# Which queue issues the four shifted-piece transfers of a scan round

## Chip, cores and metric

The kernel runs on one core of one Trainium2 chip. The metric is the device time of one execution in microseconds, as the median of several runs.

## What is computed

The reference is a two-layer backbone over 256 context and 256 latent tokens of width 1024, in float32. Each layer has three token mixers in parallel (a bidirectional diagonal state-space layer, grouped-query attention, neighbourhood attention), a gated merge, and a mixture of 16 experts with two chosen for each token. The change touches only the state-space mixer, and of it only the readout:

```python
def s5_bidirectional(u_ctx, u_lat, ...):
    ...
    _, states = lax.associative_scan(_recurrence_combine, (a, bu), axis=1)
    ...
    y = jnp.einsum('blgp,ghp->blgh', states, cm).real
    ...
    y_lat = (readout(st_f[:, n_ctx:], 0) + readout(st_b[:, :n_lat], 1)
             + dsk * u_lat.astype(f32)).astype(u_lat.dtype)
```

There are 32 groups (`SSM_GROUPS`) of 16 channels, each with 64 complex states in each direction.

## The kernel before, in words

**Chunks and rounds.** The 512 tokens are cut into 64 chunks of 8 steps (`STEP`). Within a chunk the output is a product of the 8 x 16 inputs of a group with a 128 x 128 matrix, which depends only on the lag between two steps, plus what the state at the chunk's start contributes. The scan loop has `NQ` = 8 rounds of `GQ` = 4 groups and a ninth pass that closes it, in both layers, so 16 rounds in all.

**A round q.** TensorE forms the lag products of the four groups in `turn_ps` (16 x 2 matmuls). ScalarE copies the forward half into the strip `zs` (L1288), and VectorE adds the backward half and the skip term (`readout_rows`, L1534 to L1538) and raises `zd_done`. `zs` has for each group one row of lags for each of its 16 channels. The 128 x 128 matrix of a group is made of it by a DMA with an overlapping source pattern, `lag_rows(g)`: each of 128 destination rows is a piece of 128 numbers of `zs`, shifted by one step against its neighbour. These are the shifted pieces of this text: four transfers of 64 KB from on-chip memory to on-chip memory, one for each group, into `tm[:, q % 2, g]`. All four add 16 to the semaphore `tm_in`.

**Who waits for a piece.** In round q + 1 TensorE needs `tm_in` at 64 times the rounds done before it can start the 48 matmuls into `out_ps` (the products of pieces). ScalarE waits for the same count ahead of its copy L1288, and VectorE ahead of L1534, since both overwrite `zs`. `tm` has two buffers, so from round 2 on an issuer also waits for `y_full`, the end of the products of round q - 2.

**Beside it.** In each round TensorE also does a projection or two (`qa`, `kn`, `qn`, `vn` jobs), one block of the modulation, a rotary product and a mean square, so that it isn't idle while a round's strip is made. Their weights come from HBM through a ring of `RING` = 6 slots of 1 MB. SyncE issues the loads: `next_slots` waits on `slot_used` for each load and issues it (L542), and `used_before_round` computes how many may be issued ahead of round q's pieces without waiting for something of that round. Between those groups of loads SyncE waits on `zd_done` and `y_full` and issues the pieces of groups 2 and 3 (`ON_SP` = 2, L576). ScalarE issues those of groups 0 and 1 (L1293), right behind its copy, and then goes on with the square root L1151, the squares and the copies of finished projections.

**Behind the loop.** SyncE waits for `y_free`, loads the attention bias (L547) and the turned-back `yt` (L582), and attention begins.

Of the kernel before, what the change touches and what calls it, by code (L numbers as in the profile page):

```python
# [40 lines left out]
GQ = 4  # L41
NQ = NGRP // GQ
# [84 lines left out]
def projections(l):  # L127

    return ([(l, "qa", m) for m in range(KW)] + [(l, "ka"), (l, "va")] + [(l, "kn", m) for m in range(2)] +
            [(l, "vn", m) for m in range(KW)] + [(l, "kn", m) for m in range(2, KW)] +  # L130
            [(l, "qn", m) for m in range(KW)])
# [6 lines left out]
def in_loop(fill, q):  # L138

    return fill[IN_LOOP:IN_LOOP + 2] if q == 0 else fill[IN_LOOP + 1 + q:IN_LOOP + 2 + q]  # L140
# [59 lines left out]
def used_before_round(l):  # L200

    fill, counts, done, q = projections(l), [], 0, 0
    for job, _ in slot_steps(l):
        while q <= NQ and (job[1:] in [("mr", n, 0) for n in [MOD1 + q]] or job[1] == "gate" or
                           job in in_loop(fill, q) or (job[0] == l + 1 and job[2] in next_mod(l, q))):
            counts.append(done)
            q += 1
        done += RELEASE[l].get(job, 0)
    return counts

ON_SP = 2

def tile_jobs():
# [63 lines left out]
def backbone(nc, xT, wpack, misc, ssm, dskip, rpb, const, outT):  # L279
    ctx = ExitStack()  # L280
    with ctx:
# [78 lines left out]
        tm, a2 = cut(a2, [2, GQ, P])  # L360
# [76 lines left out]
        y_full, y_free = sem("y_full"), sem("y_free")  # L437
        trig_in, trig_out = sem("trig_in"), sem("trig_out")
        cp_other = sem("cp_other")
        pow_done, cp_done, zd_done, tm_in = sem("pow_done"), sem("cp_done"), sem("zd_done"), sem("tm_in")  # L440
# [24 lines left out]
        def lag_rows(g):  # L465

            v = zs[32 * g:32 * g + GRP, 0:P]
            (step, n), (one, m) = v.ap
            return bass.AP(tensor=v.tensor, offset=v.offset, ap=[[step, n], [GRP, STEP], [one, m]])
# [65 lines left out]
        @block.sync  # L535
        def _(sp):
            sp.dma_start(con[:], const_dram).then_inc(const_in, 16)
            sp.dma_start(mis[:], misc.rearrange("l p n -> p l n")).then_inc(const_in, 16)
            sp.dma_start(x[:], xT.rearrange("(k p) n -> p k n", p=P)).then_inc(const_in, 16)
            def load(dst, arrived, n):  # L540
                src = wpack[n].rearrange("p (k n) -> p k n", k=dst.shape[1]) if len(dst.shape) == 3 else wpack[n] if isinstance(n, int) else wpack[bass.ds(n, 1)].rearrange("a p n -> (a p) n")
                sp.dma_start(dst, src).then_inc(arrived, 16)  # L542

            def load_bias(l, r):

                line = (l * GRID_H + r) * HEADS * GRID_H
                sp.dma_start(  # L547
                    bias[(r % 2) * GRID_W:(r % 2 + 1) * GRID_W, r // 2].rearrange("p h r c -> p (h r) c"),
                    bass.AP(tensor=rpb.tensor, offset=line * GRID_W * RPB_PAD + GRID_W - 1,
                            ap=[[RPB_PAD - 1, GRID_W], [GRID_W * RPB_PAD, HEADS * GRID_H], [1, GRID_W]]))\  # L550
                    .then_inc(bias_in, 16)

            for l in range(LAYERS):
                first, n_static, base = FIRST[l], N_STATIC[l], USED[l]
                if l:

                    sp.wait_ge(down_full[l - 1], before(sp, NEXP - SHELVES) * 2)
                for n in range(RING):
                    load(ring[:, n, :], slot_in[n], first + n)
                at = RING  # L560

                def next_slots(to):
                    for n in range(at, to):
                        sp.wait_ge(slot_used, base + n - RING + 1)
                        load(ring[:, n % RING, :], slot_in[n % RING], first + n)
                    return to

                for q, used in enumerate(used_before_round(l)):
                    at = next_slots(min(used + RING, n_static))
                    if q == NQ:  # L570
                        break
                    sp.wait_ge(zd_done, 2 * (l * NQ + q + 1))
                    if q >= 2:
                        sp.wait_ge(y_full, l * NQ + q - 1)
                    for g in range(GQ - ON_SP, GQ):
                        sp.dma_start(tm[:, q % 2, g], lag_rows(g)).then_inc(tm_in, 16)  # L576
                sp.wait_ge(y_free, (l + 1) * NQ)
                for r in range(GRID_H):
                    load_bias(l, r)
                sp.wait_ge(y_out, 16 * (l + 1))  # L580
                for t in range(KW):
                    sp.dma_start(yt[:, t].rearrange("p (j c) -> p j c", j=STEP),  # L582
                                 y_dram[:, t].rearrange("j p c -> p j c")).then_inc(y_in, 16)
                next_slots(n_static)
                for o in range(2):
                    sp.wait_ge(out_free[o], (l + 1) * KW)
                sp.wait_ge(glu_done, (l + 1) * KW)
                for n in range(RING):
                    load(twin[n], twin_in[n], first + n_static + RING + n)
                for n in range(N_EARLY[l]):  # L590
                    load(rest_of[l][n], rest_in[n], first + n_static + 2 * RING + n)
                for n in range(RING):

                    held = (n_static - 1 - n) // RING * RING + n
                    sp.wait_ge(slot_used, base + held + 1)
                    load(ring[:, n, :], slot_in[n], first + n_static + n)
                wait_full(sp, (l, "wo", KD - 1))
                for n in range(N_EARLY[l], N_READY[l]):
                    load(rest_of[l][n], rest_in[n], first + n_static + 2 * RING + n)
                if N_READY[l] < RING:  # L600
                    sp.wait_ge(spread_out, 16 * n_spread[l])
                    sp.wait_ge(hrow_ready[l], 2)
                    for n in range(N_READY[l], RING):
                        load(rest_of[l][n], rest_in[n], first + n_static + 2 * RING + n)
                sp.wait_ge(route_done, l + 1)
                for e in range(SHELVES, NEXP):
                    last = before(sp, e - 1 if e == NEXP - 1 else e - SHELVES + 1)
                    for n in range(RING):
                        if n == 0:
                            sp.wait_ge(gu_full[l], last * GU_STEPS[l])  # L610
                        if n == 4:
                            sp.wait_ge(down_full[l], last * DOWN_STEPS[l])
                        load(shelf_slots(l, e)[n], shelf_in(l, e, n)[0], first + n_static + e * RING + n)
            for m in range(KD):
                sp.wait_ge(fin_done, m + 1)
                sp.dma_start(outT[m * P:(m + 1) * P, :], h[:, m, CTX:]).then_inc(stored, 16)
            sp.wait_ge(stored, 16 * KD)
# [517 lines left out]
        def _(act):  # L1135
# [106 lines left out]
            for l in range(LAYERS):  # L1242
# [39 lines left out]
                for q in range(NQ + 1):  # L1282

                    if q < NQ:
                        if q:
                            act.wait_ge(tm_in, 16 * GQ * (l * NQ + q))
                        act.wait_ge(z_full[0], l * NQ + q + 1)
                        nc.scalar.copy(zs[:, (STEP - 1) * GRP:], turn_ps[:, 0, 0:P]).then_inc(z_free[0], 1)  # L1288
                        act.wait_ge(zd_done, 2 * (l * NQ + q + 1))
                        if q >= 2:  # L1290
                            act.wait_ge(y_full, l * NQ + q - 1)
                        for g in range(GQ - ON_SP):
                            act.dma_start(tm[:, q % 2, g], lag_rows(g)).then_inc(tm_in, 16)  # L1293
                    if q == NQ:
                        for n in next_mod(l, q):
                            copy_rows(l + 1, n)
                    if q < NQ:
                        for n in next_mod(l, q):
                            copy_rows(l + 1, n)
                    if q <= KW:  # L1300
                        root((l, "qk_ms", q), c0 if q < KW else 0)
                        if q < KW:
                            head_squares(l, q + 1, c0)
                    for job in in_loop(fill, q):
                        copy_projection(job, c0)
                    if q < NQ:
                        copy_rows(l, MOD1 + q)
# [888 lines left out]
```

## Time and profile before

| | us |
|---|---|
| three timed runs | 1848.09, 1860.11, 1860.85 |
| median | 1860.11 |
| the profiled execution, its own time | 1845.37 |
| its span, first to last instruction | 1843.6 |

The profile shows one execution, with busy time of each engine, waits, and the DMA queues with their packets. TensorE is busy for 1677.1 us of the span, VectorE for 703.8, ScalarE for 412.7 and GpSimd for 293.1. The first scan loop lies between 175 and 300 us of the span, the second between 1226 and 1339. In rows, PE is TensorE, DVE VectorE, ACT ScalarE, POOL GpSimd, and SPq and ACTq are the issuing queues of SyncE and ScalarE.

### The profile page before, as it was taken

What the parts mean: (1) busy time and instruction counts of PE and PEld (TensorE: products, weight loads), DVE (VectorE), ACT (ScalarE), POOL (GpSimd) and SP (SyncE); (2) the same over time, 40 slices, a digit from 0 to 9 for tenths busy, and PEclk for the clock granted to TensorE, in tenths of its full rate; (3) what the DMA queues carried; (4) which work ended last, traced back from release to release, by engine and by line L of the source; (5) the groups of instructions that cost most, each with busy time, mean ns of one, the idle gap of its engine ahead of it and who ended that gap; (6) DMA issues with size and microseconds to landing.
All of it is one profiled execution on the core that took longest, in us unless ns stands there. A gap on an engine that the chain in (4) does not pass through costs nothing.

```text
span 1843.6 us, 28760 instructions
## 1 busy us (share of the span) xinstructions
PE 1677.1 (91%) x11470; PEld 1017.1 (55%) x11470; DVE 703.8 (38%) x1564; ACT 412.7 (22%) x866; POOL 293.1 (16%) x263
## 2 busy tenths in 40 slices
PE   5999998899999999999988988999889999996697
PEld 2467555554444443555555556667547887453354
DVE  4678854731111113211101068597673111421133
ACT  4011114540000002222222250111053001331133
POOL 0004433750000001200000110045373000000000
PEclk9999989999999999999999988998799999998899
DMA  9411569149112243698999523125662346899991
GB/s 392 131 47 43 185 247 285 43 146 333 69 69 91 113 164 135 238 389 339 387 395 391 203 96 114 46 79 201 234 105 90 139 161 260 344 400 411 410 360 53
DMA packets 107338, 384.12 MB, mean 208 GB/s; under 512 B 40992, under 2 KB 60704, under 8 KB 68064
## 3 DMA queue, kind: packets, MB, share of 16 engines
q1 hardware_dynamic: 85360, 335.43, 48.6%
q0 software_dynamic: 4272, 30.67, 4.8%
q10 hardware_dynamic: 17600, 16.49, 3.1%
q8 instruction: 81, 1.33, 0.3%
q14 instruction: 25, 0.20, 0.0%
HBM read 363.16 MB, written 31.98 MB: 214 GB/s over the span
## 4 chain that ended last, share of the span: by engine, by line
PE 66%; DMA 9%; DVE 8%; SPq 7%; POOL 4%; issue 3%; ACT 2%; ACTq 0%; POOLq 0%; DVEq 0%
PE tile_ps L623 56%; SPq L542 6%; PE out_ps L623 4%; PE turn_ps L623 4%; DMA arena<-sorted_in 4%; POOL arena L2017 3%; DMA vn<-in_wpack 2%; DMA ring<-in_wpack 2%; PE turn_ps L948 1%; DVE arena L1881 1%; DMA arena<-in_rpb 1%; DMA x<-in_xT 1%; PE tile_ps L842 0%; DVE smx L1863 0%; ACT h L1395 0%
## 5 line engine op out<-in xcount | busy, mean ns | idle before, releaser
L623 PE MATMUL tile_ps<-h,ring 128*128 128x512 f32 (+1 forms) x1312 | 476.7, 518 | 5.1 <-ACT h L1158 5.0
L623 PEld LDWEIGHTS tile_ps<-h,ring 128*128 128x128 f32 x1312 | 254.0, 195 | 211.4 <-issue 195.2
L623 PE MATMUL tile_ps<-arena,ring 128*128 128x512 f32 (+1 forms) x704 | 235.3, 486 | 2.7 <-issue 2.7
L623 PE MATMUL tile_ps<-arena 128*32 128x256 f32 (+3 forms) x1872 | 192.9, 398 | 15.3 <-ACT arena L1380 4.9
L623 PEld LDWEIGHTS tile_ps<-arena,ring 128*128 128x128 f32 x704 | 133.6, 190 | 96.6 <-issue 87.6
L623 PEld LDWEIGHTS tile_ps<-arena 128*32 128x32 f32 (+2 forms) x1872 | 110.4, 131 | 57.7 <-issue 33.5
L2017 POOL TENSOR_SCALAR arena<-arena,smx 128x512 f32<-128x512 f32 (+1 forms) x96 | 128.6, 1357 | 64.9 <-DVE smx L1869 64.7
L623 PE MATMUL tile_ps<-ring,arena 128*32 128x256 f32 (+2 forms) x1008 | 94.3, 421 | 16.2 <-DMA ring<-in_wpack 11.5
L1353 ACT ACTIVATE arena<-tile_ps 128x512 f32<-128x512 f32 (+1 forms) x56 | 27.4, 490 | 347.3 <-PE tile_ps L623 347.3
L1902 DVE TENSOR_TENSOR arena<-tile_ps,arena 128x512 f32<-128x512 f32 (+1 forms) x32 | 17.9, 558 | 212.1 <-PE tile_ps L623 212.1
L623 PE MATMUL out_ps<-arena 64*128 64x64 f32 (+1 forms) x968 | 83.1, 328 | 8.0 <-issue 8.0
L623 PE MATMUL tile_ps<-qn,arena 128*64 128x256 f32 (+1 forms) x272 | 65.9, 398 | 13.4 <-DMA vn<-in_wpack 13.4
L623 PEld LDWEIGHTS tile_ps<-ring,arena 128*32 128x32 f32 (+1 forms) x1008 | 49.8, 123 | 50.8 <-issue 33.2
L1718 DVE TENSOR_TENSOR arena<-tile_ps,arena 64x256 f32<-64x256 f32 x24 | 10.0, 417 | 175.7 <-ACT arena L1228 175.7
L623 PEld LDWEIGHTS out_ps<-arena 64*128 64x128 f32 (+1 forms) x968 | 69.1, 209 | 11.9 <-issue 11.9
L1999 POOL TENSOR_TENSOR arena<-arena 128x576 f32<-128x576 f32 x16 | 20.2, 1264 | 345.6 <-PE tile_ps L623 212.2
L1980 POOL TENSOR_SCALAR h<-h,amuls,mods 128x256 f32<-128x256 f32 x12 | 12.1, 1014 | 389.8 <-DVE h L1592 353.2
L623 PE MATMUL turn_ps<-arena 64*32 64x128 f32 (+2 forms) x904 | 63.1, 330 | 9.1 <-POOL arena L2007 2.8
L1322 ACT ACTIVATE arena<-tile_ps,smx 128x512 f32<-128x512 f32 (+1 forms) x96 | 58.6, 616 | 56.7 <-DVE smx L1863 56.4
L623 PE MATMUL tile_ps<-ring,h 128*128 128x256 f32 (+1 forms) x384 | 70.4, 345 | 0.0
L948 PE MATMUL turn_ps<-con,arena 128*128 128x128 f32 x320 | 52.2, 289 | 17.0 <-DVE arena L1873 8.9
L623 PEld LDWEIGHTS tile_ps<-ring,h 128*128 128x128 f32 x384 | 62.9, 191 | 6.5
(317 smaller groups left out, 2333.4 us busy)
## 6 DMA issues: line engine op xcount, KB each, us to landing
ring<-in_wpack SPq DMA_DIRECT2D x176, 1024.0 KB, 8.9
arena<-in_wpack SPq DMA_DIRECT2D x64, 1024.0 KB, 16.0
h<-in_wpack SPq DMA_DIRECT2D x15, 1024.0 KB, 22.7
qa<-in_wpack SPq DMA_DIRECT2D x12, 1024.0 KB, 8.3
qn<-in_wpack SPq DMA_DIRECT2D x12, 1024.0 KB, 12.2
kn<-in_wpack SPq DMA_DIRECT2D x12, 1024.0 KB, 14.6
vn<-in_wpack SPq DMA_DIRECT2D x12, 1024.0 KB, 16.6
sorted_out<-arena ACTq DMA_DIRECT2D x44, 128.0 KB, 7.7
```

The source lines that it names most:

```text
L542: sp.dma_start(dst, src).then_inc(arrived, 16)
L623: return nc.tensor.matmul(out, lhsT, rhs, start=start, stop=stop)
L948: ins = nc.tensor.transpose(turn_ps[:, half, t * P:(t + 1) * P], probs[:, N % (LAG + 1), half, t * P:(t + 1) * P], c("ident"))
L1322: A(probs[:, N % (LAG + 1), half, 0:nk], bank((l, "sc", n, half))[:, 0:nk], ACT.Exp, bias=smx[:, 0, at:at + 1], accum_out=smx[:, 1, at:at ...
L1353: free(job, A(sig[:, n % 2, c0:], bank(job)[:, c0:], ACT.Sigmoid))
L1718: TT(hid1, tile_ps[0:2 * BS1, 0, 0:256], hid1, ALU.mult).then_inc(hid_done[l], 1)
L1881: link(TT(b, b, spread(c("far_cols"), 1, 2 * GRID_H), ALU.add))
L1902: free(job, TT(v, bank(job)[:, c0:], s, ALU.mult))
L1980: pool.tensor_scalar(v, v, amuls[:, nn // 2, which, k, 1:2], mods[:, nn // 2, 3 * which, k, 1:2], ALU.mult, ALU.add).then_inc(h_odd, 1)
L1999: link(TT(o0, pv[0], cv[0], ALU.mult))
L2017: pool.tensor_scalar(v, v, smx[:, 2, at:at + 1], None, ALU.mult).then_inc(prob_done, 1)
```

## The change

ScalarE issues all four pieces of a round. SyncE's loop loses its two waits and its two transfers in each round, and only loads weights. The semaphore counts stay as they are.

```diff
--- before.py
+++ after.py
@@ -207,9 +207,6 @@
             q += 1
         done += RELEASE[l].get(job, 0)
     return counts
-
-
-ON_SP = 2
 
 
 def tile_jobs():
@@ -565,15 +562,8 @@
                         load(ring[:, n % RING, :], slot_in[n % RING], first + n)
                     return to
 
-                for q, used in enumerate(used_before_round(l)):
+                for used in used_before_round(l):
                     at = next_slots(min(used + RING, n_static))
-                    if q == NQ:
-                        break
-                    sp.wait_ge(zd_done, 2 * (l * NQ + q + 1))
-                    if q >= 2:
-                        sp.wait_ge(y_full, l * NQ + q - 1)
-                    for g in range(GQ - ON_SP, GQ):
-                        sp.dma_start(tm[:, q % 2, g], lag_rows(g)).then_inc(tm_in, 16)
                 sp.wait_ge(y_free, (l + 1) * NQ)
                 for r in range(GRID_H):
                     load_bias(l, r)
@@ -1289,7 +1279,7 @@
                         act.wait_ge(zd_done, 2 * (l * NQ + q + 1))
                         if q >= 2:
                             act.wait_ge(y_full, l * NQ + q - 1)
-                        for g in range(GQ - ON_SP):
+                        for g in range(GQ):
                             act.dma_start(tm[:, q % 2, g], lag_rows(g)).then_inc(tm_in, 16)
                     if q == NQ:
                         for n in next_mod(l, q):
```

SyncE's instructions from the first weight load on, before. `ring` is the weight ring, `arena<-arena` is a shifted piece:

```order
L542 DMA ring<-in_wpack 128x2048 x20
L576 DMA arena<-arena 128x1x128 x2
L542 DMA ring<-in_wpack 128x2048 x4
L576 DMA arena<-arena 128x1x128 x2
L542 DMA ring<-in_wpack 128x2048
L576 DMA arena<-arena 128x1x128 x2
L542 DMA ring<-in_wpack 128x2048 x4
L576 DMA arena<-arena 128x1x128 x2
L542 DMA ring<-in_wpack 128x2048
```

And with the change:

```order
L539 DMA ring<-in_wpack 128x2048 x46
L544 DMA arena<-in_rpb 64x32x64 x4
L572 DMA arena<-y_scratch 128x8x64 x4
L539 DMA ring<-in_wpack 128x2048 x20
```

The pieces are gone from the list, and the 46 loads of layer 0 stand in one row, each behind its own slot alone.

ScalarE's instructions in rounds 1 and 2 of layer 0, before, from the copy of modulation rows on. `arena<-turn_ps` is the copy L1288 into `zs`, `rstd` the root, `mrow` the copy of modulation rows:

```order
L1141 COPY mrow<-tile_ps 128x512
L1288 COPY arena<-turn_ps 128x128
L1293 DMA arena<-arena 128x1x128 x2
L1151 ACTIVATE rstd<-tile_ps,con 128x512
L1209 ACTIVATE qsq<-qa 128x512
L1181 ACTIVATE qn<-tile_ps 128x512
L1141 COPY mrow<-tile_ps 128x512
L1288 COPY arena<-turn_ps 128x128
L1293 DMA arena<-arena 128x1x128 x2
```

And with the change:

```order
L1131 COPY mrow<-tile_ps 128x512
L1278 COPY arena<-turn_ps 128x128
L1283 DMA arena<-arena 128x1x128 x4
L1141 ACTIVATE rstd<-tile_ps,con 128x512
L1199 ACTIVATE qsq<-qa 128x512
L1171 ACTIVATE qn<-tile_ps 128x512
L1131 COPY mrow<-tile_ps 128x512
L1278 COPY arena<-turn_ps 128x128
L1283 DMA arena<-arena 128x1x128 x4
```

Each round has four transfers in place of two, at the same place, ahead of the root.

## Rows read from the trace of the kernel before

**Rows 1.** page, part 4, the chain that ended last, share by engine
```profile
PE 66%; DMA 9%; DVE 8%; SPq 7%; POOL 4%; issue 3%; ACT 2%; ACTq 0%; POOLq 0%; DVEq 0%
```

**Rows 2.** time line of SyncE, layer 0: start, us, queue line operation
```profile
181.18 11.70 SPq L542 DMA_DIRECT2D ring<-in_wpack  x4
...
251.63 2.06 SPq L542 DMA_DIRECT2D ring<-in_wpack  x4
253.93 1.20 SPq L576 DMA_DIRECT2D arena<-arena  x2
258.80 5.89 SPq L542 DMA_DIRECT2D ring<-in_wpack  x4
```

**Rows 3.** summary of L576, SyncE, all: issue ns min/median/max, then landing us
```profile
L576 SPq DMA_DIRECT2D arena<-arena x32: 550/599/1481, 179.6 to 1329.8; - x32
...
DMA to landing us min/median/max: 2.3/2.8/12.4
```

**Rows 4.** chain of waits, layer 0, scan loop: start, us, what
```profile
238.52 2.86 PE out_ps L623 x48
...
265.37 1.67 issue
...
287.39 7.63 DMA ring<-in_wpack
...
296.13 2.88 PE out_ps L623 x48
```

**Rows 5.** chain of waits, layer 1, scan loop
```profile
1256.22 4.68 PE out_ps L623 x48
...
1283.82 1.20 issue
...
1309.12 5.10 issue
1314.23 5.38 PE out_ps L623 x48
...
1333.87 3.98 PE out_ps L623 x48
```

**Rows 6.** DMA queues, 260 to 262 us: packets, MB, share of 16 engines
```profile
q1 hardware_dynamic: 109, 0.77, 92.9%
q10 hardware_dynamic: 109, 0.05, 8.5%
```

**Rows 7.** DMA queues, 1305.4 to 1310.8 us
```profile
q10 hardware_dynamic: 288, 0.13, 8.3%
```

**Rows 8.** summary of L542, SyncE's load issued at 253.0: landing us
```profile
DMA to landing us min/median/max: 13.4/13.4/13.4
```

**Rows 9.** summary of L576, SyncE, 253 to 268 us: landing us
```profile
DMA to landing us min/median/max: 9.5/11.0/12.4
```

**Rows 10.** DMA queues, 258 to 265.8 us
```profile
q10 hardware_dynamic: 288, 0.13, 5.9%
```

**Rows 11.** DMA queues, 265.8 to 271.1 us
```profile
q1 hardware_dynamic: 315, 2.22, 102.0%
```

**Rows 12.** DMA queues, 1283.1 to 1286.4 us
```profile
q1 hardware_dynamic: 173, 0.95, 75.3%
```

**Rows 13.** DMA queues, 1254.2 to 1256.4 us
```profile
q1 hardware_dynamic: 31, 0.17, 18.8%
```

**Rows 14.** summary of L1293, ScalarE, 1329 to 1340 us: issue ns, landing us
```profile
L1293 ACTq DMA_DIRECT2D arena<-arena x2: 565/566/567, 1329.2 to 1330.1; - x2
...
DMA to landing us min/median/max: 2.8/3.2/3.6
```

**Rows 15.** time line of SyncE, layer 1, round 7
```profile
1331.18 1.19 SPq L542 DMA_DIRECT2D ring<-in_wpack  x2
```

**Rows 16.** DMA queues, 234.7 to 237.7 us
```profile
q1 hardware_dynamic: 97, 0.55, 46.8%
```

**Rows 17.** time line of ScalarE, layer 0, round 2, with the idle time ahead
```profile
212.98 0.69 ACT L1151 ACTIVATE rstd<-tile_ps,con 128x512 f32<-128x512 f32 x1 [4.87 <-PE tile_ps L623]
```

## The prediction, made blind

> **What bounds the kernel now.** I read the page first. TensorE is on the chain of work that ended last for 66% of the 1843.6 us span, DMA for 9%, and ScalarE for 2% [rows 1]. So an edit to who issues small transfers costs time only where TensorE stands still for them. The time line of SyncE in the first scan loop then gives each round's rhythm: four weight loads of 1 MB, two shifted pieces, more weight loads [rows 2]. The summary by source line shows the pieces themselves. SyncE issues 32 of them at a median of 599 ns [rows 3]; ScalarE issues the other 32. From issue to landing a piece of SyncE's takes between 2.3 and 12.4 us, median 2.8 [rows 3]. All four pieces of a round count on one semaphore, so the landing that a line shows is the time at which that semaphore passed its count, not the fate of one piece.
>
> A round's pieces are read by TensorE's products of the next round, some 12 us later. In a round with no weights in flight the 2.8 us are far inside that. Where 4 MB of weights were issued just ahead, they are not. The chain of waits shows three such places. In round 5 of layer 0 TensorE stands 1.67 us, until 267.03 [rows 4]. In layer 1 it stands 1.20 us, until 1285.01 (round 3), and 5.10 us, until 1314.23 (round 5) [rows 5]. So the question is not what ScalarE spends on issuing, it is when the fourth piece lands beside the weights.
>
> The DMA queues, cut into short stretches, tell how they share. Queue q1 is SyncE's and q10 is ScalarE's. Between 260 and 262 us, with weights and pieces both pending, each of them started 109 packets [rows 6]. Layer 1 repeats it: q10's two pieces make 288 packets, and they take the whole of 1305.4 to 1310.8, that is 5.4 us [rows 7]. So the queues take turns packet by packet, and two pieces (288 packets) need 5.3 to 5.4 us as long as q1 holds weights. A weight packet is the long one, so a piece pays for the weight packets between its own.
>
> **What the change does to it, term by term.** Today two pieces go by q10 in turns with the weights, and at the same time two stand in q1 behind the fourth load and pass in a burst once it is through. With the change 576 packets stand in one queue and take turns with weights two at a time as long: not 5.4 us but 10.7, unless the weights run out first.
>
> Layer 0, round 5. The fourth load is issued at 253.0 and lands 13.4 us later, at 266.4 [rows 8]. SyncE's second piece, issued at 254.5, lands 12.4 us later, at 266.9 [rows 9], 0.5 us behind the load. q10's 288 packets are all between 258 and 265.8 [rows 10]. SyncE issues four more loads from 258.80 [rows 2], so q1 is full well past 265.8: 2.22 MB pass in the next 5.3 us [rows 11]. Another 288 packets end 5.3 us later, at 271.1, and with 0.5 us for the semaphore at 271.6, which is 4.6 us after 266.96. That counts from q10's last packet, at 265.8. At 54 packets a microsecond 288 need only 5.3 of those 7.8 us, so the rest is the tail of a slow engine. Without the tail the pieces take 10.7 us from 258, end at 268.9 and land at 269.4, 2.4 us later than now. A piece counts once its slowest engine is through, so I take 4.0, nearer the end with the tail (2.4 to 4.6).
>
> Layer 1, round 5. From 1310.8 [rows 7] another 5.4 us end at 1316.2, plus 0.5 is 1316.7 against 1314.2: 2.5 us. It would be 2.0 if q1 ran dry just before, and 3.4 with a slow engine's tail as in layer 0.
>
> Layer 1, round 3. After 1283.1 only 0.95 MB of weights are left [rows 12], some 116 packets, which at 54 a microsecond per queue is 2.2 us. The rest of the pieces then pass alone, about 0.4 us. That ends at 1285.7, with 0.5 at 1286.2, against 1285.0: 1.2 us (1.0 to 2.0).
>
> Layer 1, round 1. After 1254.2 there are 31 packets left in q1 [rows 13], so the end is near 1256.4 and the landing near 1256.9. TensorE's products begin at 1256.2 today [rows 5]. 0.7 us (0 to 1.3).
>
> Layer 0, round 7. The next load goes out at 287.39 [rows 4], 2 us behind the pieces. The third and fourth piece leave ScalarE 1.2 us later than now (two issues of 0.6 us), so they meet that load's packets, need 5.3 us from about 290, and land at 295.8. The products start at 296.13 [rows 4], so this is covered by a hair, and with one slow engine it is 3 us late. 1.0 us (0 to 3.2).
>
> Layer 1, round 7. ScalarE issues its second piece at 1330.1 and it lands 3.6 us later, at 1333.7 [rows 14]. The products begin at 1333.87 [rows 5]. There is no slack here at all. The fourth piece is issued 1.2 us later (1331.3), so it lands at 1334.9 at best, and it meets the loads that SyncE issues from 1331.18 [rows 15]. 1.8 us (0.5 to 3.6).
>
> The other ten rounds have no four loads just ahead of their pieces, or much time behind them. Layer 0 round 3 is the nearest: q10 is idle after 234.7 and 0.55 MB of weights are left there, which puts the landing near 237.5 [rows 16]. The next round's products begin at 238.52 [rows 4]. Zero.
>
> ScalarE's own time. ScalarE's pieces take 565 to 567 ns to issue where weights are not in the way [rows 14], SyncE's 599. 32 more at 0.6 us are 19 us, 1.2 in each round. In the round at 212.98 ScalarE waits 4.87 us for TensorE after its pieces [rows 17], and the other rounds look alike, so TensorE's projections and column products hide it. The exceptions are the rounds just behind the loop's start, where ScalarE goes straight on to a square root. There VectorE's reciprocal starts up to 1.2 us later, but TensorE is in the projections behind it and waits for neither. I cost it at nothing. If that cover were gone it would be 1.2 us in each of 16 rounds, 19 us. It is the upper bound of this term. The lower bound is zero, since ScalarE is handed work and relieved of none.
>
> What SyncE gains. A load no longer stands behind a piece. The four loads at 181.18 come right behind two pieces [rows 2], and may go out sooner, by those issues and the wait ahead of them. Nothing waits for them there. One load of that loop is on the chain, that of 287.39 [rows 4], and it goes out with its slot, behind no piece. So the gain is nothing.
>
> The sum is 4.0 + 2.5 + 1.2 + 0.7 + 1.0 + 1.8 = 11.2 us, with 5.9 from the low ends and 18.1 from the high ones.
>
> The Trainium skill bears on two of these places. "DMA: Bandwidth & Descriptors", section "Queues, rings and completion order", says that a DMA engine goes round its queues packet by packet and gives some 9 to 17 descriptors as a typical packet. The trace agrees with the turns but not with that size for these pieces, as 109 to 109 is one for one. By turns of that size a piece's eight packets on an engine would pass in one turn, and the change would bring time, which is the second rival below. The same page, section "Issuing engines are not separate DMA queues", says that starting DMAs from several engines saves only issue time. By that the change would cost nothing but ScalarE's issues, the first rival.
>
> **The rivals.** First, the order does not matter: the same bytes pass the same 16 engines, and the last piece lands when it did. For it: today's last landing is that of the load ahead plus 0.5 us, and SyncE's burst costs q1 little. Against it: a piece in a queue with 31 others gets every second packet only, whatever the total is. It gives 0 to 2 us, 1847.
>
> Second, faster. Today the last to land are SyncE's pieces behind the fourth load: in layer 1 q10 is done at 1310.8 while TensorE waits until 1314.2. If ScalarE's queue took several packets for each of q1's, or if the start of its packets were what is slow (none begins before 258, 4 us after the issue at 253.93), all four would be through where two are now. Layer 1 round 5 would gain 3.4 - 0.5 = 2.9 us, round 3 about 1.2, layer 0 round 5 about 0.6: 4.7 us in all, 1841. It decides from more than two packets in a turn. Against it stands 109 to 109.
>
> Third, slower by more. The same 48 products take 5.38 us behind the 5.10 us stand [rows 5] and 2.88 at 296.13 [rows 4]. If the new stands (layer 0 round 7, layer 1 rounds 1, 3 and 7) each bring such a slow stretch, which is 2.5 us for the products and, in proportion, some 2 for the column products and modulation behind them, three more are 14 us: 1845 + 11 + 14 = 1870. For it: what stands ahead of that slow stretch is a wait of just this kind. Against it: round 1 of layer 1 is slow already, with 4.68 us for its 48 [rows 5], and round 7 with 3.98.
>
> **How the numbers follow.** My forecast 0.55, order does not matter 0.2, faster 0.1, slower by more 0.15. The profiled execution took 1845.4 us, 1.8 above its span, so 1857 by the sum. The three timed runs are 1848.1, 1860.1 and 1860.9, so the median lies 15 us above the profiled one with no change at all. As the base for a median I take 1857, midway between the median of the three (1860.1) and that of all four (1854.1), and get 1868. The range goes from the fastest base with a small cost, 1850, to the slowest with the third rival cut short, 1882. About 1% (18.6 us) is what a measurement tells from no change. My forecast is inside it, and so is the first rival. Slower by over 1% needs the third rival or the high ends, 0.17. Faster by over 1% needs a base that moved, since no case here brings it, 0.04.
>
> **What would show it.** In the changed profile q10 should hold 576 packets in each round, twice as long beside weights (10.7 us in round 5 of layer 1), and every 2 us with as many packets of q1 as of q10. The stand ahead of the products of pieces should be near 5.7 us in layer 0 round 5 and near 7.6 in layer 1 round 5, with new ones of about 1 us in layer 1 round 7. ScalarE's root should still wait for TensorE. It would be wrong if those stands shrank, if q10 got more packets than q1, or if ScalarE's issues showed up ahead of a TensorE wait.

## The result and the profile after

| | before | after |
|---|---|---|
| median of the timed runs, us | 1851.25 (6 runs) | 1870.76 (6 runs) |
| lowest to highest, us | 1846.06 to 1860.85 | 1866.75 to 1874.49 |
| the profiled execution, us | 1845.37 | 1871.07 |
| its span, us | 1843.6 | 1869.4 |

The ratio is 1.0099, with a 95% interval of 1.0064 to 1.0135. That is 18 us slower (12 to 25). The interval doesn't hold 1, so the cost is real, though it is only 1%. The two profiled executions are 25.8 us apart, more than the 18, as the profiled one of before lies 5.9 us below its median. What follows explains those 25.8 us. A "stand" is TensorE's wait ahead of the products of pieces.

The page of the changed kernel, part 3 (queue: packets, MB, share of 16 engines) and a line of part 5 (operation, count | busy, mean ns | idle before it, what ended it):

```profile
q1 hardware_dynamic: 80752, 333.33, 47.5%
...
q10 hardware_dynamic: 22208, 18.59, 3.7%
...
L613 PE MATMUL out_ps<-arena 64*128 64x64 f32 (+1 forms) x968 | 87.9, 340 | 24.1 <-issue 24.1
```

L613 is L623 of before. Before, q1 had 85360 packets and q10 17600. So 4608 changed queue, which is 32 pieces of 144. The products of pieces are where TensorE stands: 24.1 us of idle time ahead of them, against 8.0 before.

The chain of waits of the changed kernel, first scan loop (start, us, what):

```profile
240.82 1.39 issue
242.21 3.15 PE out_ps L613 x48
...
259.50 10.89 DMA ring<-in_wpack
...
272.10 6.92 issue
279.02 5.38 PE out_ps L613 x48
...
308.37 2.39 issue
310.76 3.42 PE out_ps L613 x48
```

Against [rows 4]: the stand ahead of the products of round 5 is 6.92 us, not 1.67. Round 3 has a new one of 1.39 us and round 7 one of 2.39. "DMA ring" at 259.50 is the time from the issue of a weight load to its landing; TensorE itself waits only at its end, for 1.79 us. The profile of before has no such wait there.

The same view, second scan loop:

```profile
1267.47 4.17 PE out_ps L613 x48
...
1295.09 3.52 issue
1298.62 5.39 PE out_ps L613 x48
...
1324.28 9.84 issue
1334.12 5.39 PE out_ps L613 x48
...
1346.66 5.31 PE out_ps L613 x48
1351.98 5.43 PE tile_ps L613 x24
...
1359.18 3.78 PE out_ps L613 x48
```

Against [rows 5]: 3.52 us for 1.20 in round 3, 9.84 for 5.10 in round 5, nothing in rounds 1 and 7. There is a second difference. The products of round 3 take 5.39 us where they took 3.06, and those of round 6 take 5.31 where they took 2.86. The lines of the kernel before, with those of round 5 of layer 0 ahead of them:

```profile
267.03 5.38 PE out_ps L623 x48
...
1285.01 3.06 PE out_ps L623 x48
...
1326.33 2.86 PE out_ps L623 x48
```

From the start of each loop to its end, layer 0 is 11.2 us longer and layer 1 13.8. In layer 0 nearly all of it is the standing just listed (1.39 + 5.25 + 2.39 + 1.79 = 10.8). In layer 1 it is 2.3 + 4.7 of new standing, and the rest, 6.8, is the same work done slower. The windows of the changed kernel show how (stretch, length, PE busy, PEld, DVE, ACT, POOL, PEclk, DMA share, GB/s):

```profile
1324.30:1334.10 9.80, 0.00 (x0) 0.01 (x1) 3.24 (x10) 0.04 (x1) 0.00 (x0) 0.62 0.79 307
1334.10:1346.60 12.50, 11.79 (x105) 8.28 (x105) 6.57 (x12) 0.81 (x2) 4.23 (x3) 0.50 0.33 82
1346.60:1359.00 12.40, 11.61 (x87) 8.43 (x80) 3.32 (x12) 0.85 (x2) 0.00 (x0) 0.56 0.59 191
```

and this one of the kernel before, from the products of round 6 to past those of round 7:

```profile
1326.00:1339.00 13.00, 11.23 (x155) 9.21 (x139) 5.19 (x17) 0.85 (x2) 0.00 (x0) 0.86 0.85 311
```

TensorE does nothing for 9.8 us. Then the granted clock is 0.50, the lower of the two levels, for the next 12.5 us, and 0.56 in the 12.4 after. Before, it was back at full speed by round 6, with 0.86 in its window. So in layer 1 the change is paid for twice: once in the stands, once in slower work behind them. In layer 0 it isn't: the products of round 5 take 5.38 us behind the stand of 6.92 us and took the same 5.38 behind the one of 1.67. The slow stretch was there behind the short stand already, and the longer one added nothing to it.

Outside the loops the two executions differ by 0.8 us in all: 4.0 slower ahead of the first loop, 3.9 faster between the two, 0.7 slower behind the second. Nothing that the change touches runs ahead of the first loop. Single executions of the kernel before were between 1839 and 1872 us over the study, so these parts are left as scatter.

The queues, each a piece of the trace of the changed kernel. From 268 to 270 us, with weights and pieces pending:

```profile
q1 hardware_dynamic: 104, 0.77, 94.1%
q10 hardware_dynamic: 105, 0.05, 8.8%
```

Round 5 of layer 1. ScalarE issues from 1317.37. From 1319.4 to 1321.3:

```profile
q10 hardware_dynamic: 1, 0.00, 0.1%
```

and from 1321.3 to 1333.5:

```profile
q1 hardware_dynamic: 554, 4.00, 80.6%
q10 hardware_dynamic: 575, 0.26, 7.9%
```

That is the forecast picture: one for one, 576 packets behind each other. It takes 12.2 us, and 3.9 pass before the first. The first 10 us of it, from 1321.3 to 1331.3, and a part of the end, from 1332 to 1332.6:

```profile
q10 hardware_dynamic: 498, 0.23, 8.4%
```

```profile
q10 hardware_dynamic: 15, 0.01, 3.3%
```

That is 50 packets a microsecond at first. At the end 0.6 us would pass some 30 packets at that rate, and 15 pass. Most engines are through, and some are not. The last five come by 1333.5.

ScalarE's side, time line (start, us, operation; in brackets idle time ahead):

```profile
212.55 2.50 ACTq L1283 DMA_DIRECT2D arena<-arena  x4
216.97 0.69 ACT L1141 ACTIVATE rstd<-tile_ps,con 128x512 f32<-128x512 f32 x1 [4.87 <-PE tile_ps L613]
...
1298.55 0.27 ACT L1278 COPY arena<-turn_ps 128x128 f32<-128x128 f32 x1 [4.63 <-DMA arena<-arena]
```

Four issues take 2.5 us. The root behind them still waits 4.87 us for TensorE, to the digit what [rows 17] has.

### The profile page after: what moved, and what is told of

Same layout as the page of the kernel before. It is cut to its first block, busy times and chain, and to the rows that moved or that the text cites. A ratio compares the mean times of both kernels' runs of the same rounds, so it can differ in the third digit from the quotient of the medians.

```text
span 1869.4 us, 28748 instructions
## 1 busy us (share of the span) xinstructions
PE 1685.3 (90%) x11470; PEld 1025.4 (55%) x11470; DVE 704.2 (38%) x1564; ACT 412.4 (22%) x866; POOL 293.0 (16%) x263
## 3 DMA queue, kind: packets, MB, share of 16 engines
q0 software_dynamic: 4272, 30.67, 4.8%
## 4 chain that ended last, share of the span: by engine, by line
PE 67%; DMA 8%; DVE 8%; SPq 6%; POOL 4%; issue 4%; ACT 2%; ACTq 0%; POOLq 0%; DVEq 0%
PE tile_ps L613 56%; SPq L539 6%; PE out_ps L613 4%; PE turn_ps L613 4%; POOL arena L2007 3%; DMA arena<-sorted_in 3%; DMA ring<-in_wpack 2%; DMA vn<-in_wpack 2%; PE turn_ps L938 1%; DVE arena L1871 1%; DMA x<-in_xT 1%; DVE smx L1853 1%; PE tile_ps L832 0%; ACT arena L1370 0%; ACT h L1148 0%
## 5 line engine op out<-in xcount | busy, mean ns | idle before, releaser
L613 PE MATMUL tile_ps<-h,ring 128*128 128x512 f32 (+1 forms) x1312 | 476.0, 518 | 4.2 <-ACT h L1148 4.1
L613 PEld LDWEIGHTS tile_ps<-h,ring 128*128 128x128 f32 x1312 | 253.2, 194 | 210.5 <-issue 191.9
L613 PE MATMUL tile_ps<-arena,ring 128*128 128x512 f32 (+1 forms) x704 | 235.3, 486 | 2.7 <-issue 2.7
L613 PE MATMUL tile_ps<-arena 128*32 128x256 f32 (+3 forms) x1872 | 191.2, 396 | 15.4 <-ACT arena L1370 4.9
L613 PEld LDWEIGHTS tile_ps<-arena,ring 128*128 128x128 f32 x704 | 133.6, 190 | 96.6 <-issue 87.6
L613 PEld LDWEIGHTS tile_ps<-arena 128*32 128x32 f32 (+2 forms) x1872 | 110.0, 130 | 57.4 <-issue 33.1
L613 PE MATMUL tile_ps<-ring,arena 128*32 128x256 f32 (+2 forms) x1008 | 94.2, 420 | 17.2 <-DMA ring<-in_wpack 12.6
L613 PE MATMUL out_ps<-arena 64*128 64x64 f32 (+1 forms) x968 | 87.9, 340 | 24.1 <-issue 24.1
L613 PEld LDWEIGHTS out_ps<-arena 64*128 64x128 f32 (+1 forms) x968 | 73.9, 223 | 28.1 <-issue 28.1
L613 PEld LDWEIGHTS tile_ps<-ring,arena 128*32 128x32 f32 (+1 forms) x1008 | 49.5, 123 | 52.1 <-issue 34.3
L613 PE MATMUL tile_ps<-qn,arena 128*64 128x256 f32 (+1 forms) x272 | 66.2, 400 | 12.0 <-DMA vn<-in_wpack 12.0
L613 PE MATMUL tile_ps<-ring,h 128*128 128x256 f32 (+1 forms) x384 | 72.2, 350 | 0.0
L613 PE MATMUL turn_ps<-arena 64*32 64x128 f32 (+2 forms) x904 | 62.7, 330 | 10.4 <-POOL arena L1997 2.8
L613 PEld LDWEIGHTS tile_ps<-ring,h 128*128 128x128 f32 x384 | 64.2, 194 | 7.0
```

What stands on the lines that cost most here:

```text
L613: return nc.tensor.matmul(out, lhsT, rhs, start=start, stop=stop)
```

## The experiments

My theory: the cost is the fourth piece's landing, because all pieces of a round stand in a queue that gets one packet for each of the weight queue's. The rivals: ScalarE's issue time; SyncE, relieved of its two waits, sends weights earlier and crowds the pieces; and that the split itself is of no value, only the queue that the pieces stand in. Ratios are to the kernel before, on the same chip. The stands are read from each kernel's chain of waits, in one profiled execution.

**All four on SyncE.**

```diff
-ON_SP = 2
+ON_SP = 4
```

> The kernel before with all four pieces issued by SyncE (ON_SP = 4), none by ScalarE. Theory (the two queues take turns packet by packet, so that pieces in ScalarE's queue pay one weight packet each, while pieces in SyncE's pass in a burst behind the loads ahead of them): q10 holds no pieces, the last piece lands within about 1 us of the last load ahead of it, so TensorE's stand in layer 1 round 5 is near 5 us or a little less as before (4 to 6 us), not 9.8, and the time is that of before within 0.3% (ratio 0.997 to 1.003). Rival 1 (four pieces of a round from any one issuer are late because they are issued one after another): the stands grow as in the change and the ratio is near 1.01. Rival 2 (ScalarE's issue time costs): faster than before, since ScalarE issues none, by as much as the change was slower.

Measured: 1850.19 us, ratio 0.9993 (0.9966 to 1.0019). Stands: 2.10 us in round 5 of layer 0; 1.45, 5.25 and 0.64 in rounds 3, 5 and 7 of layer 1. The chain of waits in round 5 of layer 1:

```profile
1309.07 5.25 issue
1314.32 5.39 PE out_ps L623 x48
```

The issuer with all four pieces isn't what costs. Behind the weights in their own queue all four pass in the burst that two took, and TensorE stands 5.25 us where it stood 5.10. That excludes "four from one engine are slow". What is left are the queue and ScalarE as the issuer, and the runs below part those two.

**Three on ScalarE, one on SyncE.**

```diff
-ON_SP = 2
+ON_SP = 1
```

> The kernel before with three pieces issued by ScalarE and one by SyncE (ON_SP = 1). Theory of turns: q10 has 432 packets in a round with weights, 8 us instead of 5.4 or 10.7, so the stand in layer 1 round 5 is between those of before and after, near 7 us (5.1 and 9.8 were measured), and the ratio to before is about 1.004 (1.001 to 1.007). Rival (the cost comes from SyncE being free of its waits, so that loads go out at other times): SyncE still waits here, so the ratio is 1.000.

Measured: 1858.3 us, ratio 1.0015 (0.9988 to 1.0042). Stands: 0.90 in round 5 of layer 0 (and 1.48 for a weight load just ahead); 2.10, 5.99 and 4.03 in rounds 3, 5 and 7 of layer 1. In layer 1 rounds 3 and 5 lie between those of two and of four pieces, as the theory has it. Round 5 of layer 0 (1.67 before) and round 7 of layer 1 (none before and none with four) don't. This profiled execution is a long one, 1869.8 us, 11.5 over the median of its kernel. The time alone decides nothing, since the interval holds no cost as well as 0.4%.

**The change, with SyncE's waits kept.** SyncE waits as before and issues no piece.

```diff
-                for used in used_before_round(l):
+                for q, used in enumerate(used_before_round(l)):
                     at = next_slots(min(used + RING, n_static))
+                    if q == NQ:
+                        break
+                    sp.wait_ge(zd_done, 2 * (l * NQ + q + 1))
+                    if q >= 2:
+                        sp.wait_ge(y_full, l * NQ + q - 1)
```

> The changed kernel (ScalarE issues all four pieces), but SyncE keeps its waits on zd_done and y_full in each round, and only issues nothing behind them, so its loads go out as before. Theory of turns: nothing is better than in the change, ratio to before 1.007 to 1.013, stand in layer 1 round 5 near 9.8 us. Rival (loads that go out earlier fill the queues ahead of the pieces): as before, ratio 0.998 to 1.003, stand near 5 us.

Measured: 1870.95 us, ratio 1.0112 (1.0068 to 1.0156), the changed kernel's time. Its chain in rounds 5 and 7 of layer 1:

```profile
1318.54 8.41 issue
1326.95 5.38 PE out_ps L618 x48
...
1347.31 4.94 issue
1352.26 5.40 PE out_ps L618 x48
```

The freed SyncE isn't the cause. With its waits kept the stands fall elsewhere (a new one in round 7 of layer 1, a smaller one in round 5, none in rounds 3 and 7 of layer 0), but they sum to 22.2 us, against 24.1 in the changed kernel and 8.0 before.

**ScalarE's issue time alone.** The kernel before, and in each round ScalarE issues two more transfers of 1 KB that nobody waits for in the loop. The output is unchanged.

```diff
+                        for g in range(2):
+                            act.dma_start(idle_dram[(l * NQ + q) * 2 + g], con[0:16, 0:16]).then_inc(idle_out, 16)
```

> The kernel before, with two more DMAs of 1 KB (16 rows of 64 bytes, from a constant to a scratch tensor that nothing reads) issued by ScalarE in each round behind its two pieces. ScalarE issues four DMAs in a round as in the change, while its queue gets 32 small packets on 16 engines and not 256 of pieces. Theory of turns: about no change, ratio 0.998 to 1.003, since ScalarE's issues are hidden behind TensorE. Rival (ScalarE's issue time, 1.2 us a round, costs): ratio 1.005 to 1.012.

Measured: 1853.24 us, ratio 1.0006 (0.9982 to 1.0029). Round 5 of layer 1:

```profile
1314.33 5.13 issue
```

Thirty-two more issues on ScalarE cost under 0.3%. The stands are about those of before (2.14, 1.44 and 5.13 us, for 1.67, 1.20 and 5.10). ScalarE's queue got 64 small packets more in each round, half of them for the semaphore. So the issues by themselves don't cost. What is left are the pieces' own packets in that queue.

**The weights in smaller packets.** If a piece pays for the weight packet ahead of each of its own, packets of 2 KB in place of 8 KB should take most of the cost away, with the pieces where the change puts them. Each load of the scan loop is cut in four by columns; three of the four raise a second semaphore that TensorE waits for too.

```diff
-                        load(ring[:, n % RING, :], slot_in[n % RING], first + n)
+                        for k in range(PARTS):
+                            cols = slice(k * SLOT // PARTS, (k + 1) * SLOT // PARTS)
+                            sp.dma_start(ring[:, n % RING, cols], wpack[first + n][:, cols])\
+                                .then_inc(slot_in[n % RING] if k == 0 else part_in[n % RING], 16)
```

> The changed kernel, with each weight load from the seventh to the end of the scan loop cut into four DMAs of 512 columns, so that a weight packet is 2 KB and not 8 KB. The bytes are the same. Theory of turns (one packet of q10 for one of q1, and the size of q1's packet is what a piece pays): eight pieces' packets on an engine pay 0.08 us each and not 0.31, so 576 packets pass in 3.5 to 5 us, not 10.7, and TensorE's stands go below those of the kernel before: under 2 us in layer 1 round 5 (9.8 now). Ratio to before 0.990 to 1.002. Rival (ScalarE's queue is served last, or is slow by itself): the stand in layer 1 round 5 stays above 7 us and the ratio near 1.01.

Measured: 1854.13 us, ratio 1.0025 (1.0001 to 1.0050). The chain in round 5 of layer 1, and the queues from 1308 to 1309 us:

```profile
1308.92 3.55 issue
1312.47 5.39 PE out_ps L622 x48
```

```profile
q1 hardware_dynamic: 168, 0.31, 79.3%
q10 hardware_dynamic: 178, 0.08, 28.1%
```

In this microsecond, in the middle of the burst, it is still about one for one, but the pieces move 178 packets and not 54. The 576 packets took 5.0 us and not 12.2. The stand falls from 9.84 us to 3.55, those of layer 0 round 5 and layer 1 round 3 are gone, and of the 0.99% that the change costs 0.74 come back, some 14 of the 18 us. What stays are waits for weights in their place (2.0 and 1.3 us), this stand, and a new one of 1.50 us in round 7 of layer 1. I had expected under 2 us of standing. The first packet still comes 3.6 us after the issue at 1303.19, which the expectation had not counted. This is the run that shows the mechanism, since which queue the pieces stand in, and who issues them, did not change. One thing changed beside the size: SyncE needs longer to issue a load, so the weights enter their queue more slowly. They were still in flight all through the burst (852 packets of q1 between 1306.7 and 1311.9), so the pieces did not get through for want of weights.

**The same cut in the kernel before.**

> The kernel before with the same cut of the loads, pieces issued two and two. Theory: q10's two pieces are through early, but SyncE's two still stand behind four whole loads, so the stand in layer 1 round 5 stays near 5 us (4 to 6.5), and the ratio to before is 0.998 to 1.006 (SyncE issues four times as many loads). Rival (small weight packets help everything): stand under 2 us and faster than before.

Measured: 1872.92 us, ratio 1.0114 (1.0093 to 1.0136), far outside what either theory gave. The time line of SyncE in layer 0 shows what I left out:

```profile
255.37 9.12 SPq L573 DMA_DIRECT2D ring<-in_wpack  x16
264.59 1.19 SPq L585 DMA_DIRECT2D arena<-arena  x2
```

Before, four loads take 2.06 us and the pieces go out at 253.93 [rows 2]. Sixteen smaller ones take 9.12 us, and SyncE's pieces stand behind their issue. The stands are 4.45, 7.55 and 1.39 us in rounds 3, 5 and 7 of layer 1, and 3.4 us in all in layer 0. So the cut pays only where the pieces are not behind it in the same instruction stream. With loads this small the change's order of issue is the better one: 1854 us with it, 1873 without.

**Pieces ahead of weights.** Two ways to keep the queues free when the pieces go out. First the kernel before, with a round's loads issued behind the next round's pieces:

```diff
-                    at = next_slots(min(used + RING, n_static))
+                    at = next_slots(min(limits[max(q - 1, 0)] + RING, n_static))
```

> The kernel before with SyncE's loads of a round moved behind its two pieces (the loads that a round's slots allow are issued behind the next round's pieces, so the pieces find no loads just ahead of them). Theory: pieces land 3 to 4 us after their issue in every round and the three stands for pieces go to zero, 8 us of waits and the slow products behind them; the loads go out 2 to 10 us later, which TensorE may feel as waits for the ring. Ratio to before 0.988 to 1.003. Rival (the loads have no such room): new waits for the ring of more than 8 us in the two loops, and slower than before.

Second the changed kernel with the same lines, and SyncE waiting for the pieces to land ahead of the next loads:

```diff
+                    sp.wait_ge(tm_in, 16 * GQ * (l * NQ + q + 1))
```

> The changed kernel, with SyncE issuing the loads of a round only once the next round's four pieces have landed (it waits on tm_in). ScalarE issues all four pieces. Theory: without weights in flight 576 packets of q10 pass in about 2 us, the stands for pieces vanish although ScalarE issues all four, and the time is that of the run with pieces first, within 0.4%, well below the changed kernel's: ratio to before 0.990 to 1.005. Rival (four issues by ScalarE cost by themselves): ratio above 1.006.

Measured: 1869.56 us, ratio 1.0095 (1.0065 to 1.0125), and 1878.25 us, ratio 1.0150 (1.0122 to 1.0178). The chain of the first in layer 0:

```profile
275.91 5.61 DMA ring<-in_wpack
...
293.38 5.64 DMA ring<-in_wpack
```

and of the second:

```profile
281.64 2.52 DMA arena<-arena
284.17 4.74 DMA ring<-in_wpack
```

In both the stands for pieces are gone. The pieces now land 2.3 to 6.9 us after their issue in the first and 2.4 to 4.0 us in the second. TensorE waits for weights in their place: 22.5 us in the two loops of the first (up to 6.05 in one wait) and 26.1 in those of the second (up to 7.54), where it was 0.7 before. The loads have no room in this loop, so that the pieces cannot be given the queues alone. The rival of the first experiment, that the loads come too late, was right, and my forecast of the time missed in both. The second ratio lies where its rival, the cost of ScalarE's issues, had put it, but the waits are for weights.

**Pieces on two queues, none of them the weights'.** ScalarE issues groups 0 and 1, GpSimd groups 2 and 3 with a semaphore of their own, and SyncE only loads.

```diff
+                    for g in range(GQ - ON_POOL, GQ):
+                        pool.dma_start(tm[:, q % 2, g], lag_rows(g)).then_inc(tm_soft, 16)
```

> The changed kernel with two of a round's four pieces moved to a third queue: ScalarE issues groups 0 and 1, GpSimd groups 2 and 3 (with a semaphore of their own), SyncE only loads. GpSimd issues them while it waits for the round's products anyway. Theory of turns: each queue with work gets a packet in turn, so both pairs pass beside each other in about 5.5 us of weights, none waits behind the fourth load. The stand in layer 1 round 5 goes below that of the kernel before, to 1 to 3.5 us (5.1 before, 9.8 changed), layer 1 round 3 and layer 0 round 5 to under 1 us. Ratio to before 0.993 to 1.000. Rival (what counts is how many pieces are in flight outside SyncE's queue, four in the change and four here): stands near 9.8 us and ratio near 1.01. Rival 2 (GpSimd's own issue takes microseconds and delays its weights of the readout, cp): longer waits for GpSimd ahead of the lag products, ratio above 1.003.

Measured: 1853.77 us, ratio 1.0007 (0.9980 to 1.0035). Stands: none in layer 0 round 5; 0.30, 2.67 and 2.72 us in rounds 3, 5 and 7 of layer 1. From the page's part 3 and the summary of GpSimd's line (issue ns, then landing us):

```profile
q0 software_dynamic: 5296, 32.77, 5.2%
q10 hardware_dynamic: 17600, 16.49, 3.1%
```

```profile
L1994 POOL DMA_DIRECT2D arena<-arena x32: 517/538/697, 180.7 to 1342.5; - x32
...
DMA to landing us min/median/max: 2.3/5.4/6.8
```

GpSimd's queue has 1024 packets more than in the other kernels (4272), for 32 pieces: 32 each, where the other queues make 144 of one. The longest landing of these pieces is 6.8 us, against 12.4 of SyncE's and 11.3 of ScalarE's before; that fewer turns to wait for are the reason fits this, but isn't tested apart. While all three queues have work they take turns as two did, from 1320 to 1321.5 us:

```profile
q1 hardware_dynamic: 57, 0.47, 81.5%
q0 software_dynamic: 49, 0.13, 22.7%
q10 hardware_dynamic: 57, 0.03, 6.8%
```

Each of the two hardware queues now gets 38 packets a microsecond and not 54. Against the change the stands shrank as expected, but the one in round 7 was not expected. The time is that of before, where I had looked for up to 0.7% less. The same with the loads cut in four as well:

> The same with each weight load up to the end of the scan loop cut into four DMAs of 512 columns, 2 KB a packet. Theory: the pieces are through before they are needed in every round, the stands for pieces are under 1.5 us in all (3.6 us in layer 1 round 5 with ScalarE issuing all four), and what is left is SyncE's issue of four times as many DMAs. Ratio to before 0.994 to 1.002, not better than the whole loads with GpSimd by more than 0.2%. Rival (the loads cut small are bad by themselves): above 1.004.

Measured: 1859.11 us, ratio 1.0039 (1.0014 to 1.0064). No stand for pieces is over 0.34 us, but the slow blocks are still there. The products at 1333.96 take 5.39 us, behind a wait of 4.54 us for GpSimd's work.

So taking the stands away is not enough for a gain: where TensorE idles for another reason in the same place, the slow stretch stays. Part of that other reason is the new issuer. In the second loop TensorE's waits for GpSimd ahead of the lag products sum to 4.5 us before, 7.2 with GpSimd issuing pieces, and 10.0 with the loads cut as well, which is the wait that the second rival above named. How much of the time each of these costs was not taken apart.

## Why the prediction was right, and where not

**The mechanism** was right, and it is shown, not argued: one packet for one (104 to 105), 576 packets in one line, and the run with 2 KB weight packets behind all four pieces on ScalarE, which gets most of the time back. The Trainium skill ("DMA: Bandwidth & Descriptors", section "Issuing engines are not separate DMA queues") says that starting DMAs from several engines saves only the issue time. For the engine that is so here, with the issues at no cost (1.0006). But the choice also sets the queue, and with it with whom a transfer takes turns, so it does more than save issue time: the same four pieces give 0.9993 in one queue and 1.0099 in the other.

**Layer 0, round 5** was put at +4.0, within 2.4 to 4.6. The stand grew by 5.25 us. From issue to last landing the pieces took 13.0 us before [rows 2, 9] and 18.0 after, so +5.0; the working with the tail had given 4.6 and I took less. The result lies above the range.

**Layer 1, round 5** was put at +2.5 (2.0 to 3.4), and is +4.7. Here is the largest miss of the sum's terms. The step that failed is "another 5.4 us end at 1316.2". The 576 packets took 12.2 us, not 10.7: the rate was 50 a microsecond over the first 10 us, not 54, and the last 78 packets took 2.2 us, a tail of slow engines that I had just allowed in layer 0 and left out here. The rest is 0.8 us by which TensorE came sooner after ScalarE's first issue than before (6.9 us, not 7.7).

**Layer 1, round 3** was +1.2 (1.0 to 2.0), and is +2.3 in the stand. The forecast let the weights run dry after 288 + 116 = 404 packets of q1. Beside the 576 of q10, between 1287.7 and 1298.3, q1 started 485, which at 54 a microsecond is an estimated 1.5 us more. That is enough for the 1.1 us that the term fell short. Why there were more was not tested. **Layer 0, round 7** was +1.0 and is 2.4 of standing, inside its bounds (0 to 3.2).

**Layer 0, round 3** was put at zero, by 1 us of room: 1.39 us of standing. **Layer 1, rounds 1 and 7** were put at 0.7 and 1.8 and cost nothing. For round 7 that is below its range (0.5 to 3.6). Its products begin 25.1 us after those of round 5, where it was 19.6 [rows 5]: the longer, slower stretch ahead of it covers its pieces. One delay hid another, which adding terms cannot see.

**ScalarE's time** was costed at nothing: right (ratio 1.0006 with two more issues a round, and the 4.87 us in front of the root). **What SyncE gains**, nothing: no gain shows (1.0099 with SyncE free, 1.0112 with its waits kept). The new wait of 1.79 us for weights in layer 0 was not a term. Its cause stays open: the kernel before with ScalarE's small extra transfers, where loads and pieces go out as they did, has one of 1.68 us at the same place.

**The rivals.** "The order does not matter" and "faster" fell with the rows above. "Slower by more", which I held apart from the forecast with 0.15, was in truth part of what happened. New standing in the two loops sums to 1.39 + 5.25 + 2.39 + 2.32 + 4.74 = 16.1 us in the profiled execution, and slower work behind it to 6.8 more in layer 1. I had tied the slow stretches to new stands in rounds 7, 1 and 3; it came in round 3 and by lengthening that behind round 5. The forecast itself had no term for slower work. These 6.8 us are the largest part of what separates the sum of 11.2 from the 25.0 us by which the two loops grew, ahead of the 4.9 us by which the stands were put too low.

**The sum and the time.** 11.2 us were forecast and 18 (12 to 25) measured. The predicted 1868 lies closer to the measured 1871 than that, since the base I added it to, 1857, was 6 us above the median of before over six runs. The two errors offset each other in part, so that the time was met better than the cost is luck.

## What to carry to other kernels

A small transfer in a queue of its own, beside a queue of bulk loads with long packets, pays one long packet for each of its own. Behind the bulk queue's last load it would wait for the loads and then pass in a burst. So count packets. In round 5 of layer 1, 288 packets in the other queue took 5.4 us and were through 3.4 us before TensorE could go on, so it did not wait for them; 576 took 12.2 us and outlasted the loads. Two and two, all four behind the loads, and two each in two other queues give the same time here; only all four in the other queue cost. Shorter packets in the bulk queue shrink that cost (1.0025 for 1.0099), but the many smaller issues must not stand ahead of something urgent on the same engine (1.0114). When TensorE is left standing, look at the granted clock behind the stand: in one loop here slower work was half of the price, in the other nearly nothing.

## What the runs showed of the hardware

While both queues had work the turns were one packet for one at both lengths: 104 to 105 with weight packets of 8 KB against 512 bytes, 168 to 178 with 2 KB. With three queues at work it was 57, 57 and 49. Behind weights in flight a piece's first packet came 3.9 us after its issue (one packet of q10 by 1321.3, the issue at 1317.37), and 4.0 us in the kernel before (1301.44 to 1305.4). GpSimd's queue made 32 packets of the transfer of which the other queues make 144. And 9.8 us without TensorE work were followed by 12.5 us at the lower clock level, while 1.67 us of standing in layer 0, at full clock, were followed by 5.4 us of products at the lower level too (window 267.0 to 272.4 of the kernel before, granted clock 0.50).
